# Hybrid decoder layer on eight cores: x tiles held on the load queue until an earlier weight tile has landed, and a new order of small loads, sums, gate loads and norm steps

### Which function is being tuned?

```python
def reference(x, c, ada_w, ada_b, norm1_g, w_in, pool_w, pool_b, pool_scale, q_norm_g, k_norm_g,
              attn_out_g, w_out, norm2_g, w_up, conv_w, conv_b, w_down):
    # D_MODEL 1024, SEQ 1024, BATCH 1, D_FF 2816, 8 heads of 64, all float32
    c_act = jax.nn.silu(c)
    mod = c_act @ ada_w + ada_b                      # 1024 -> 6 * 1024
    shift1, scale1, gate1, shift2, scale2, gate2 = jnp.split(mod, 6, axis=-1)
    h = modulate(rmsnorm(x, norm1_g), shift1, scale1)      # h * (1 + scale) + shift
    u, q, k, v = split(h @ w_in)                     # 512 columns each
    y_pool = pool_mixer(u, pool_w, pool_b, pool_scale)     # trailing means over 2, 4, 8, 16
    o = stick_breaking_attention(rmsnorm(q per head), rmsnorm(k per head), v)
    mix = concatenate([y_pool, rmsnorm(o per head)])
    x = x + gate1 * (mix @ w_out)
    h2 = modulate(rmsnorm(x, norm2_g), shift2, scale2)
    gate, val = split(causal_depthwise_conv(h2 @ w_up, conv_w, conv_b))
    return x + gate2 * ((silu(gate) * val) @ w_down)
```

### What was edited?

- SyncE: from x tile 2 on, the load of x tile k (`xj`) is not issued before weight tile k-2 has landed.
- The load of `head` moves from second on ScalarE's queue to first on SyncE's.
- Shift tiles (ada 8 to 11) come one place later in the stream; `par` is loaded behind weight tile 5, not 3. VectorE's sums and products of the shift follow that order.
- VectorE's one reduction over the eight squared tiles becomes three halving additions.
- `ada_sum(16)` no longer stands ahead of `padded_queries`; the sums of later steps move along.
- ScalarE: `query_squares` ahead of `row_rstd(3)`, `query_rstd` ahead of `row_rstd(4)`. TensorE: both shift rows behind the fourth of eight query steps.
- Gate2 loads stand behind tiles 7, 10, 14, 17 (before: 4, 7, 10, 13) and are used in tiles 10, 13, 17, 20 (before: 8, 11, 14, 17).
- The second norm: GpSimd adds squared tiles 1 and 2 onto tile 0, and TensorE sums six tiles over the partitions, not eight.

```diff
--- before.py
+++ after.py
@@ -69,15 +69,15 @@
 POOL_IN = 5
 DOWN_LAG = 2
 
-SUMS_AHEAD = range(17, 19)
-SUMS_IN = tuple(tuple(range(a, b)) for a, b in ((19, 20), (20, 21), (21, 22), (22, 24), (24, 26), (26, 26), (26, 29), (29, 31), (31, 36)))
+SUMS_AHEAD = range(16, 18)
+SUMS_IN = tuple(tuple(range(a, b)) for a, b in ((18, 20), (20, 21), (21, 22), (22, 24), (24, 26), (26, 26), (26, 29), (29, 31), (31, 36)))
 LAST_SUMS = (range(36, 39), range(39, 40))
 FIRST_OF_MORE = 20
-ADA_FIRST = (0, 1, 2, 3, 4, 5, 8, 6, 9, 7, 10, 11, 12, 13, 14, 15)
+ADA_FIRST = (0, 1, 2, 3, 4, 5, 6, 8, 7, 9, 10, 11, 12, 13, 14, 15)
 ADA_NTH = {**{n: i + 1 for i, n in enumerate(ADA_FIRST)}, **{n: n + 1 for n in range(len(ADA_FIRST), 5 * KT)}}
 
-GATE2_AFTER = {4: 0, 7: 1, 10: 2, 13: 3}
-GATE2_IN = {8: 0, 11: 1, 14: 2, 17: 3}
+GATE2_AFTER = {7: 0, 10: 1, 14: 2, 17: 3}
+GATE2_IN = {10: 0, 13: 1, 17: 2, 20: 3}
 
 FIRST = (("c", KT), ("ident", P))
 SPREAD = 4
@@ -113,8 +113,8 @@
 
     s = []
     for k in range(KT):
-        s += [("ada", k), ("xj", k), ("w", k)] + ([("ada", k + 4)] if k >= 4 else [])
-    s += [("x", 4), ("ada", 12), ("xr", 0), ("ada", 13), ("xo", 0), ("ada", 14), ("xr", 1), ("ada", 15)]
+        s += [("ada", k), ("xj", k), ("w", k)] + ([("ada", k + 3)] if k >= 5 else [])
+    s += [("ada", 11), ("x", 4), ("ada", 12), ("xr", 0), ("ada", 13), ("xo", 0), ("ada", 14), ("xr", 1), ("ada", 15)]
     s += [("q", j) for j in range(KT // 2)] + [("xr", 2), ("xr", 3), ("u", 0), ("xr", 4), ("u", 1), ("x", 5), ("u", 2), ("u", 3)]
     s += [("ada", 16), ("ada", 17), ("ada", 18), ("x", 6), ("xr", 5), ("ada", 19), ("ada", 20), ("x", 7), ("xr", 6), ("ada", 21), ("ada", 22), ("xr", 7)]
     for n in range(23, 5 * KT):
@@ -308,9 +308,9 @@
         s_pool, s_pooled, s_y, s_mixp = (sem("pool_step"), sem("pooled_ready"), sem("pool_map_in_psum"),
                                          sem("pool_mix_ready"))
         s_osq, s_oms, s_orstd, s_mixo = sem("o_squared"), sem("o_mean_squares"), sem("o_rstd"), sem("o_mix_ready")
-        s_proj, s_x2, s_sq2, s_ms2, s_rstd2, s_h2a, s_h2 = (
+        s_proj, s_x2, s_sq2, s_ms2, s_rstd2, s_h2a, s_h2, s_sq2sum = (
             sem("out_proj_in_psum"), sem("x2_ready"), sem("x2_squared"), sem("x2_mean_squares"), sem("x2_rstd"),
-            sem("h2_scaled"), sem("h2_ready"))
+            sem("h2_scaled"), sem("h2_ready"), sem("first_x2_squares_summed"))
         s_xturn, s_xrows = sem("x2_turned"), sem("x2_rows_ready")
         s_gate, s_val = sem("gate_in_psum"), sem("val_in_psum")
         s_cbase, s_ctap, s_conv = sem("conv_base_ready"), sem("conv_tap_added"), sem("conv_ready")
@@ -434,6 +434,7 @@
                 j = slot_of[chunk]
                 sp.dma_start(ring[j][:, :], w[len(W_STREAM) + TILES.index(chunk)]).then_inc(s_ring[j], 16)
 
+            sp.dma_start(head_sb[:, :], head).then_inc(s_head, 16)
             n_w = 0
             for chunk in STREAM:
                 kind, n = chunk
@@ -455,6 +456,8 @@
                         sp.dma_start(tab2_sb[:, :], tab2).then_inc(s_tab2, 16)
                     continue
                 if kind == "xj":
+                    if n >= 2:
+                        sp.wait_ge(s_slab[n - 2], 16)
                     sp.dma_start(xj_sb[:, n, :], xj[n]).then_inc(s_xj[n], 16)
                     continue
                 if kind == "w":
@@ -465,7 +468,7 @@
                     else:
                         sp.dma_start(w_raw[:, n, :], w[n_w]).then_inc(s_slab[n], 16)
                     n_w += 1
-                    if n == 3:
+                    if n == 5:
                         sp.dma_start(par_sb[:, :], par).then_inc(s_par, 16)
                     continue
                 if kind == "tiles":
@@ -556,6 +559,12 @@
             for n in range(KT):
                 shift_of(n)
 
+            pool.wait_ge(s_sq2, 3)
+            for m in (1, 2):
+                if m == 2:
+                    pool.wait_ge(s_sq2sum, 1)
+                g_.tensor_tensor(sq2[:, 0:Q], sq2[:, 0:Q], sq2[:, Q * m:Q * m + Q], ALU.add).then_inc(s_sq2sum, 1)
+
             pool.wait_ge(s_cact, 1)
 
             pool.wait_ge(s_h2, KT)
@@ -570,7 +579,6 @@
         def _(act):
             a_ = nc.scalar
             a_.dma_start(c_one[0:P:P // SPREAD, :], c1).then_inc(s_c1, 16)
-            a_.dma_start(head_sb[:, :], head).then_inc(s_head, 16)
             act.preload_act_table_set("silu_and_others")
             act.wait_ge(s_cps, 1)
             a_.activation(c_row[:, :].rearrange("p (q n) -> p q n", q=SPREAD), ps[:, JOINT:JOINT + SPREAD, 0:D // SPREAD],
@@ -752,10 +760,10 @@
             row_rstd(2)
             key_squares(1)
             key_rstd(1)
+            query_squares()
             row_rstd(3)
-            query_squares()
+            query_rstd()
             row_rstd(4)
-            query_rstd()
             x_high(5)
             key_cols(0)
             for t in range(STEPS):
@@ -1049,18 +1057,21 @@
                     ada_sum(k + 1)
                 if k > 1:
                     w_low(k)
-                if k >= 4:
-                    ada_sum(KT + k - 4)
                 if k >= 5:
-                    shift_product(k - 5)
+                    ada_sum(KT + k - 5)
+                if k >= 6:
+                    shift_product(k - 6)
             x_low(4)
-            for k in range(4, 7):
+            for k in range(3, 6):
                 ada_sum(KT + k)
                 shift_product(k - 1)
             dve.wait_ge(s_sq, 1)
-            v_.tensor_reduce(sq_sum[:, :], sq[:, :, :].rearrange("p k t -> p t k"), AXIS.X, ALU.add).then_inc(s_sqsum, 1)
-            ada_sum(15)
-            shift_product(6)
+            for n in (4, 2):
+                chained(v_.tensor_tensor(sq[:, 0:n, :], sq[:, 0:n, :], sq[:, n:2 * n, :], ALU.add))
+            v_.tensor_tensor(sq_sum[:, :], sq[:, 0, :], sq[:, 1, :], ALU.add).then_inc(s_sqsum, 1)
+            for k in range(6, KT):
+                ada_sum(KT + k)
+                shift_product(k - 1)
             shift_product(7)
             dve.wait_ge(s_rstd, 1)
             v_.tensor_tensor(h_own[:, :, :], x_own[:, :, :], bc(rstd_own[:, :], [P, KT, OWN], 1),
@@ -1079,7 +1090,6 @@
             value_rows(2)
             key_rows(3)
             value_rows(3)
-            ada_sum(16)
             padded_queries()
             dve.wait_ge(s_qpad, 4)
             mixed_queries(0)
@@ -1427,10 +1437,11 @@
             own_mean_squares()
             for k in range(KT):
                 values(4, k)
-            shift_row(0)
-            shift_row(1)
             for k in range(KT):
                 queries(k)
+                if k == 3:
+                    shift_row(0)
+                    shift_row(1)
             pe.wait_ge(s_vraw, 4)
             pooled_input(0)
             query_means()
@@ -1480,8 +1491,10 @@
             pe.wait_ge(s_mixo, PAIRS)
             for m in range(KT):
                 project(m, (GROUPS + 2, GROUPS + 3)).then_inc(s_proj, 1)
-            for m in range(KT):
-                pe.wait_ge(s_sq2, m + 1)
+            pe.wait_ge(s_sq2sum, 2)
+            for m in (0, *range(3, KT)):
+                if m:
+                    pe.wait_ge(s_sq2, m + 1)
                 mm = t_.matmul(ps[:, Z0 + 2, 0:Q], ones[:, :], sq2[:, Q * m:Q * m + Q], start=(m == 0), stop=(m == KT - 1))
             mm.then_inc(s_ms2, 1)
```

### What does the profiler show before the change?

One profiled execution on the slowest core, in us unless ns is written; L12 is line 12 of the kernel. 1 busy time (PEld: TensorE's weight loads), 2 busy tenths in 40 slices (PEclk: granted clock), 3 DMA queues, 4 the chain that ended last, 5 costly groups with the idle time before them and its releaser, 6 DMA issues.

```text
span 292.5 us, 5286 instructions; the slowest of 8 cores (289.7 to 292.5 us)
## 1 busy us (share of the span) xinstructions
PE 278.6 (95%) x1906; PEld 249.3 (85%) x1906; DVE 221.6 (76%) x419; ACT 152.6 (52%) x355; POOL 57.2 (20%) x41
## 2 busy tenths in 40 slices
PE   4599999999999999999999999999999997999993
PEld 3488888888988887888889999999999997899992
DVE  0684699895789977879969496898976965757574
ACT  4464343667849888655353263544536353354440
POOL 1000015520000000000000000390953919400001
PEclk9999999999999999999999999999999999999998
DMA  7999999999988952299999999999999999999702
GB/s 160 336 327 333 337 304 315 316 346 335 343 279 272 287 165 75 74 285 310 359 313 312 320 341 337 344 336 313 306 341 337 342 347 302 306 334 347 266 5 72
DMA packets 24800, 83.94 MB, mean 287 GB/s; under 512 B 2884, under 2 KB 3912, under 8 KB 24776
## 3 DMA queue, kind: packets, MB, share of 16 engines
q1 hardware_dynamic: 24480, 83.47, 87.6%
q10 hardware_dynamic: 296, 0.14, 0.2%
HBM read 83.08 MB, written 0.52 MB: 286 GB/s over the span
## 4 chain that ended last, share of the span: by engine, by line
PE 62%; DMA 26%; DVE 7%; issue 2%; SPq 1%; POOL 0%; ACT 0%; ACTq 0%; DVEq 0%
DMA ring<-w 23%; PE ps L1255 22%; PE ps L1231 12%; PE ps L1518 8%; PE ps L1271 4%; PE ps L1272 4%; PE ps L1273 4%; PE ps L1363 3%; DVE ring L862 3%; DMA head<-head 3%; PE ps L1529 2%; PE ps L1348 1%; DVE w_lo L869 1%; DVE shift_sum L890 1%; PE ps L1491 1%
## 5 line engine op out<-in xcount | busy, mean ns | idle before, releaser
L862 DVE SCALAR_TENSOR_TENSOR ring<-ring,c_row 128x1024 f32<-128x1024 f32 x34 | 41.2, 1222 | 11.0 <-DMA ring<-w 11.0
L1271 PE MATMUL ps<-w_hi,x_hi 128*128 128x512 f32 x120 | 48.0, 400 | 0.0
L1272 PE MATMUL ps<-w_lo,x_hi 128*128 128x512 f32 x120 | 46.9, 391 | 0.0
L1273 PE MATMUL ps<-w_hi,x_lo 128*128 128x512 f32 x120 | 46.9, 390 | 0.0
L812 ACT ACTIVATE cgate<-ps,params 128x128 f32<-128x128 f32 x22 | 10.0, 456 | 47.0 <-PE ps L1255 43.1
L534 POOL TENSOR_TENSOR key_slot<-key_slot,c_act 128x1024 f32<-128x1024 f32 x4 | 7.7, 1915 | 131.2 <-DMA key_slot<-w 131.2
L1255 PEld LDWEIGHTS ps<-h,value_slot 128*128 128x128 f32 x256 | 29.9, 190 | 0.5
L1255 PE MATMUL ps<-h,value_slot 128*128 128x132 f32 x256 | 30.3, 276 | 0.0
L1172 DVE SCALAR_TENSOR_TENSOR cgate<-ps,params,cgate 128x128 f32<-128x128 f32 x44 | 15.4, 350 | 19.6 <-ACT cgate L812 18.8
L1273 PEld LDWEIGHTS ps<-w_hi,x_lo 128*128 128x128 f32 x120 | 22.6, 188 | 4.9
L1271 PEld LDWEIGHTS ps<-w_hi,x_hi 128*128 128x128 f32 x120 | 22.6, 188 | 4.2
(11 more groups left out here) (187 smaller groups left out, 574.9 us busy)
## 6 DMA issues: line engine op xcount, KB each, us to landing
ring<-w SPq DMA_DIRECT2D x52, 512.0 KB, 13.1
key_slot<-w SPq DMA_DIRECT2D x32, 512.0 KB, 19.0
value_slot<-w SPq DMA_DIRECT2D x32, 512.0 KB, 18.7
w_slab<-w SPq DMA_DIRECT2D x14, 512.0 KB, 11.0
w_raw<-w SPq DMA_DIRECT2D x7, 512.0 KB, 13.2
ring<-xr SPq DMA_DIRECT2D x7, 512.0 KB, 11.1
xj<-xj SPq DMA_DIRECT2D x8, 256.0 KB, 12.1
x_raw<-xb SPq DMA_DIRECT2D x4, 512.0 KB, 11.5
```

What stands on the lines that cost most here:

```text
L862: v_.scalar_tensor_tensor(out=src, in0=src, scalar=1.0, in1=c_row[:, :], op0=ALU.mult, op1=ALU.mult, accum_out=mod_sum[:, n:n + 1]).then_i ...
L1271: t_.matmul(dst, hi, w_hi[:, k, :], start=(k == 0), stop=False)
L1272: t_.matmul(dst, hi, w_lo[:, k, :], start=False, stop=False)
L1273: return t_.matmul(dst, lo, w_hi[:, k, :], start=False, stop=(k == KT - 1))
```

### What were the times without the change?

| | |
|---|---|
| time, median of 3 runs | 293.59 us (293.53 to 296.68) |
| the profiled execution | 294.42 us |
| its span, slowest core (core 4) | 292.5 us |
| spans of the eight cores | 289.7 to 292.5 us |
| busy: PE, DVE, ACT, POOL | 95%, 76%, 52%, 20% |
| HBM | 83.08 MB read, 286 GB/s over the span |

### What was predicted before the run?

The prediction took TensorE, busy 95% of the span, to bound the kernel. Gains of 2.4 + 0.6 + 0.3 + 1.0 = 4.3 us took 293.6 to 289.3 us, range 286.3 to 292.8.

### Did it help?

Slower: a run takes 0.78% more time than it did.

The changed kernel takes 296.83 us (median of 7, 295.52 to 297.99), the kernel before, run beside it, 294.06 us (median of 7, 293.53 to 296.68): 1.0078 times the time before, 95% interval 1.0042 to 1.0113. By this ratio the change makes the kernel slower by about 2.3 us, where 4.3 us less were forecast. The profiled execution took 297.63 us; spans of its cores are 292.1 to 295.6 us (core 1).

The account below looks back on a forecast made before the run.

Parts of the forecast that it names:

- TensorE bounds the kernel: Whole kernel: TensorE is busy 95% of the span, so a change gains only where TensorE waits.
- The start, 2.4 us: Start to first product: head first on the queue lets VectorE's first sum start earlier; 2.4 us gained of a 2.96 wait.
- the 2.85 that was held for the most: Start: upper bound in us on how far the chain head, sum, gain, w_hi, product moves up (9.33 - 6.48).
- The slow stretch behind the warm-up: First four products, 2.08 us against 1.08 later: up to 2 us more gain or 1 us less; nothing added.
- The wait of 0.6 us for the mixed queries: Middle: TensorE's 0.6 us wait goes, as the sixteenth sum no longer stands before the mixed queries.
- The hold, the halving additions and the six-tile norm sum, 0.3 us: Middle: the hold on x tiles, VectorE's halving additions and the six-tile norm sum, counted as 0.3 us gained together.
- The feed-forward, 1.0 us: Weight-tile wait of 1.6 us near 244 us: fewer gate2 loads ahead of the tile, 1.0 us counted as gained.
- The rival, gate2 quarters too late: Feed-forward: last two gate2 quarters each miss by 3 us or so, start's gain lost; 297 us, chance of slower 0.05.

### Why was the prediction wrong?

The cause of the slower kernel is two moved pieces of work that the prediction did not price. Both put something onto a chain that TensorE waits for, on every core. Moving the two shift-row matmuls behind the fourth query step delays ScalarE, which takes the query squares only behind seven microseconds of work that needs the shift row; it costs 2.1 us. Moving one modulation sum into attention step 0 puts 1.15 us of VectorE ahead of the carried sums, the losses and the key sums, for which ScalarE waits in turn; it costs 1.2 us. With both put back and all else of the change kept, the kernel took 0.9953 times the time before (0.9908 to 0.9999), against 1.0078 with them, and the two stretches of TensorE's work in which they lie fell from 24.0 to 21.9 us and from 76.0 to 74.8 us on all eight cores. In medians of the cores 2.1 and 1.2 us are lost so, and 0.3 (what is left of the earlier start), 1.1 (at the queries) and 0.2 us (in the feed-forward) are won: 1.7 us more in all, where the median span grew by 1.8 us (291.1 to 292.9).

**TensorE bounds the kernel, so what other engines and the queue save elsewhere is off the path.** The first half holds. The step that failed is what was made of it: only waits that the trace already had were priced, and moved work was taken as free where TensorE did not wait yet. The trace had the rows for both. At the query means three cores already waited 0.3 to 0.8 us, and on core 4 ScalarE had some 0.4 us to spare (squares done at 78.59 + 0.65 = 79.24 us, query means at 79.68). In attention step 1 ScalarE waited 1.31 us for VectorE's key sum, so there VectorE had nothing to spare.

**The start, 2.4 us.** The mechanism was right and the term too large: in the median of the cores the first product came 1.75 us earlier. On the slowest cores it was 3.2 us (12.08 to 8.89), more than the 2.85 that was held for the most, as that bound came from one core's c_row, done at 6.48 us; on the other it was done at 5.18. That the gain would reach the end failed. Fifty microseconds later TensorE needs the key banks empty, and ScalarE empties them only after it squared x_own. That load lands at 53.9 to 55.9 us before and at 54.4 to 56.3 us after, so it does not move with the start; it stands in a queue that is full from 8 us on (DMA share 0.95 to 1.02). At the own mean squares 0.3 of the 1.75 us are left. With head first as the only change, all eight cores wait 1.6 to 3.3 us there and the time is 1.0006 times the time before (0.9961 to 1.0051). With the squares moved behind the copies, the wait is gone and the own mean squares come 2.3 us earlier, but TensorE waits for its own normed rows instead, which the later squares hold up: the first scores come at 86.6 against 87.0 us.

**The slow stretch behind the warm-up.** It was left out of the sum, and rightly: on the slowest cores the four first products take 2.07 us (2.08 before), and first product to second k step takes 7.4 us in the median of the cores (7.2 before).

**The wait of 0.6 us for the mixed queries.** In the changed kernel it did not go: 0.45 us on every core, as the query means before it came later. With the shift rows first it is gone, and own mean squares to first scores takes 21.9 us against 23.0 before. So this mechanism was right and its term too small: 1.1 us and not 0.6, for seven of the eight cores waited there, 0.3 to 1.6 us, and the 0.6 was that of one core. No run separates the sum from ScalarE's earlier query squares in it. The moved shift rows took this gain and more.

**The hold, the halving additions and the six-tile norm sum, 0.3 us.** Without the hold the ratio is 1.0065 (1.0024 to 1.0105), so no worth of it shows. The halving additions were not tried alone. Output norm to feed-forward takes 13.74 us, not 13.68: GpSimd's two additions give TensorE a new wait of 0.2 to 0.5 us and save it the sums of two tiles. That wait grows where the squares come late: in the run without the hold it was 2.3 us on the slowest core, where VectorE stood behind three late weight tiles.

**The feed-forward, 1.0 us.** The stall of 1.6 us near 244 us is gone, as said, but it was one core's: seven of the eight did not have it, and in their median the stretch went from 110.8 to 110.65 us. A page of the slowest core had been taken for all. Waits for a weight tile came further on instead: one core of the changed kernel waited 0.4 us at 265 us, and on a slower chip five of sixteen cores (three with the two moves put back, two without the hold) 0.4 to 0.8 us between 262 and 269 us. Whether the later gate2 loads are their cause, no run shows.

**The rival, gate2 quarters too late.** It did not happen; the last two quarters cost no wait, and the slower time came another way than that sentence had it. That the 297 us given with it are near the measured 296.83 is luck.

What stays open: whether the start's 1.75 us reach the end once the two moves, the squares and the chain of shift products are all put right together. That kernel was not tried.

### What carries over to other kernels?

An earlier start is worth what the tightest later arrival allows: before counting it, go along the bounding engine and look for the first instruction that needs something whose time does not move with it, here a load in a full queue. And an engine that is off the path has, at each place, a slack of its own: price every moved operation there, by the time between its result and its consumer, even where the trace shows no wait, and follow the result through the engines in between; here VectorE's sum reached TensorE by way of ScalarE. Read the waits on all cores and not on the slowest alone; one core's stall of 1.6 us was 0.2 us of the median.

### What did the runs show of the hardware?

- A load of 72 bytes a partition, second on ScalarE's queue, landed at 8.2 to 9.3 us on the eight cores; first on SyncE's queue, at 2.3 to 3.3 us. The Trainium skill, "DMA: Bandwidth & Descriptors", Queues, rings and completion order, says that each DMA engine takes turns between the queues that have work for it; the late arrival beside SyncE's full queue shows that this does not make a small load quick. No run separates the queue from the place in it.
- The same stand did not always bring the clock down. In the changed kernel three cores on which TensorE stood 1.85, 2.07 and 3.46 us behind the key copies fell to the lower level (granted 0.50 to 0.52 at 58 to 60 us), and two on which it stood 2.24 and 2.48 us stayed at 1.00. With the shift rows and the sum put back, a core that stood 3.83 us stayed at 1.00, and one that stood 2.02 us fell (0.71 from 56 to 60 us).
- There is a third level besides 1.00 and the half. In the run with the shift rows ahead of the queries, TensorE of core 2 started 17 matmuls in 4 us with a granted clock of 0.81, and core 1 of the same die 20 at 1.00 (from the busy times by stretch, core 2, then core 1):

```profile
60.00:64.00 4.00, 4.00 (x17) 3.33 (x16) 3.80 (x5) 2.22 (x6) 1.90 (x2) 0.81 1.01 325
```

```profile
60.00:64.00 4.00, 4.00 (x20) 3.30 (x20) 3.79 (x5) 2.09 (x8) 2.75 (x2) 1.00 1.00 300
```

  It came to two cores of a die and left the other two alone. The Trainium skill, "TensorE: Matmul & The Clock Gate", Part 1, has a limiter of this size, 13/16 of the clock, that takes a whole die; here the measurement differs.
